# Value projection cut into pieces between the steps of attention, with keys projected ahead of queries

## The edit

The query, key and value projections are reordered: the 8 key tiles come first, then the 8 query tiles, and between query tiles 2 to 6 the key rows are transposed into PSUM banks 4 to 7 and copied by ScalarE into `vtok`, from where they are stored. Only value tile 0 is projected before attention. Value tile h (h of 1 to 7) is multiplied in three pieces of 9, 21 and 18 matmuls at the step ahead of head h's first and at its first two steps, then evacuated by VectorE, transposed by 6 transposes at the third step, and copied to `vtok` by ScalarE. The weights of value tiles 2 to 7 are split in attention as well. The value tiles take PSUM banks 6 and 7, so attention's transposes keep one bank (4) instead of two, and its outputs one (5) instead of two. Scores wait for the rotation of their own head's queries only. Sample pages 0 to 2 lie where the weights are, so their loads wait for the last value tiles; the values are stored in three parts, by heads. Two stage boundaries are gone.

```diff
-        kout = at("kout", [128, 2, D], f32, slots)
...
-        tails = at("tails", [128, 2, 5, 64], f32, slots + 24576)
-        ident_m = at("ident_m", [128, 128], bf16, slots + 24576 + 2560)
-        neg_m = at("neg_m", [128, 128], bf16, slots + 24576 + 2560 + 512)
+        gaps = [slots + 4 * KD * 512 + DT * 512, slots + 5 * KD * 512 + DT * 512]
+        tails = [at(f"tails{i}", [128, 5, 64], f32, gaps[i]) for i in range(2)]
+        ident_m = at("ident_m", [128, 128], bf16, gaps[0] + 1280)
+        neg_m = at("neg_m", [128, 128], bf16, gaps[1] + 1280)
+        assert 1280 + 256 <= (KD - DT) * 512
...
-        p_kv = two_tiles("kv", DT, win, OFF_QKV + D)
+        p_k = two_tiles("k", DT // 2, win, OFF_QKV + D)
+        p_v = two_tiles("v", DT // 2, win, OFF_QKV + 2 * D)
         p_wo = two_tiles("wo", DT // 2, ins["w_out"][0], 0, NMETA)
         p_a = Phase("pa", DT, DT, (win, ins["w_proj_a"][0]), 128, (OFF_GA, 0), c0=NMETA)
         p_b = Phase("pb", DT, DT, (win, ins["w_proj_b"][0]), 128, (OFF_GB, 0), c0=NMETA)
-        order = [up1, down1, p_xm, p_om, p_a, p_q, p_kv, p_b, p_wo, up2, down2]
+        order = [up1, down1, p_xm, p_om, p_a, p_k, p_q, p_v, p_b, p_wo, up2, down2]
...
+        KROWS = {2: (0, 1), 3: (2,), 4: (3,), 5: (4,), 6: (5,)}
...
-            "rotary": ["d" if kind == "k" else "a" for kind, _ in ROTARY],
+            "rotary": ["a"] * 6,
...
-        SLOTS = [i % 5 for i in range(13)] + [3, 4, 0]
+        SLOTS = [3, 0, 1, 2, 4] * 3 + [3]
...
+        V_PARTS = {-1: ((0, 0, 3),), 0: ((0, 3, DT), (1, 0, 2)), 1: ((1, 2, DT),)}
+        def v_at(g):
+            return [(h, g - step(h, 0)) for h in range(1, HD) if -1 <= g - step(h, 0) <= 2]
+        def split_at(g):
+            return [h for h in range(2, HD) if g == step(h - 1, 1)]
+        V_STORES = ((0, 4), (4, 3), (7, 1))
...
+            for n in range(2 * DT):
+                p, t, _ = rotated(n)
+                load(sp, p, t // 2, t % 2)
+                if n >= 2:
+                    exchange(n - 2)
+                if n >= DT + 4:
+                    store_k(n - DT - 4)
+            for h in range(2):
+                load(sp, p_v, 0, h)
+                exchange(2 * DT - 2 + h)
+                store_k(4 + h)
+            for h in range(2, 4):
+                load(sp, p_v, h // 2, h % 2)
...
+            def store_v(part):
+                h0, n_ = V_STORES[part]
+                more(sp, vtok_ready, h0 + n_)
+                for i, (t0, n) in enumerate(BLOCKS):
+                    dst = v_prompt[0, 0, t0:t0 + n] if i < 5 else v_sample[0].rearrange("b t h d -> (b t) h d")
+                    sp.dma_start(dst[:, h0:h0 + n_, :].rearrange("t h d -> t (h d)"),
+                                 vtok[0:n, i, 128 * h0:128 * (h0 + n_)]).then_inc(stored, 16)
...
+            for h in range(4, HD - 1):
+                load(sp, p_v, h // 2, h % 2)
             for i, (is_v, b) in enumerate(PAGES):
+                if i == 1:
+                    store_v(0)
+                    load(sp, p_v, HD // 2 - 1, 1)
+                    for s in range(2):
+                        sp.wait_ge(lo_done[s], p_v.before + p_v.n)
+                if i == 2:
+                    sp.wait_ge(mm_done[0], p_v.before + p_v.n)
+                if i == 3:
+                    store_v(1)
+                    sp.wait_ge(mm_done[1], p_v.before + p_v.n)
+                if i == 4:
+                    store_v(2)
                 if i == 14:
                     for s in range(2):
                         sp.dma_start(b_raw[s][:, :, :], panel(p_b.w[s], 0, DT, p_b.col[s])).then_inc(loaded[s], 16)
-                if i == 3:
+                if i == 0:
                     more(sp, own_ready, 1)
-                if i in (3, 4):
-                    sp.wait_ge(s_full, ITEMS.index((4 * (i - 3) + 3, 3)) + 1)
+                if i in (0, 4):
+                    sp.wait_ge(s_full, step(4 * (SLOTS[i] - 3) + 3, 3) + 1)
...
-            pair(p_q, (xn, xn))
-            pair(p_kv, (xn, xn))
-            end(pe, pe_stage)
-            pe.wait_ge(rot_ready, 2 * DT)
-            pe.wait_ge(evac[0], p_kv.ev0 + p_kv.n)
-            for n, (kind, i) in enumerate(ROTARY, first_job["rotary"]):
-                if ring_bank(n) == 2 or kind == "v":
-                    pe.wait_ge(evac[1], p_kv.ev0 + p_kv.n)
-                ring_free(pe, n)
-                (t0, nt), tile = BLOCKS[i], 2 * DT if kind == "v" else DT
-                transpose8(n, lambda f: qkv[:, tile + f, t0:t0 + nt], nt)
-            end(pe, pe_stage)
+            pair(p_k, (xn, xn))
+            def k_rows(i):
+                t0, nt = BLOCKS[i]
+                b = krows_bank(i)
+                if i == 0:
+                    pe.wait_ge(rot_ready, DT)
+                if i >= 2:
+                    ring_done(pe, kr(i - 2))
+                for f in range(DT):
+                    mm = transpose(ps[0:nt, b + f // 4, 128 * (f % 4):128 * (f % 4) + 128], qkv[:, DT + f, t0:t0 + nt], 128)
+                mm.then_inc(ring_full, 1)
+            for t in range(DT):
+                pe.wait_ge(evac[t % 2], t // 2 + p_q.ev0)
+                product(pe, p_q, t // 2, t % 2, 2 * (t % 2), xn_hi, xn_lo)
+                for i in KROWS.get(t, ()):
+                    k_rows(i)
+            def v_part(h, half, k0, k1):
+                if half == 0 and k0 == 0:
+                    pe.wait_ge(lo_done[h % 2], p_v.before + h // 2 + 1)
+                    if h >= 1:
+                        more(pe, vtok_ready, h)
+                cols = slice(half * H2, half * H2 + H2)
+                for k in range(k0, k1):
+                    for a, (w, x) in enumerate(((w_hi, xn_hi), (w_hi, xn_lo), (w_lo, xn_hi))):
+                        mm = pe.matmul(ps[:, 6 + half, 0:H2], w[h % 2][:, k, :], x[:, k, cols],
+                                       start=k == 0 and a == 0, stop=k == DT - 1 and a == 2)
+                if half == 1 and k1 == DT:
+                    mm.then_inc(mm_done[h % 2], 1)
+            def v_rows(h):
+                pe.wait_ge(evac[h % 2], p_v.ev0 + h // 2 + 1)
+                for blk, (t0, nt) in enumerate(BLOCKS):
+                    c0 = 128 * (blk % 4)
+                    mm = transpose(ps[0:nt, 6 + blk // 4, c0:c0 + 128], t2[h % 2][:, t0:t0 + nt], 128)
+                mm.then_inc(vt_full.sem, 1)
+            def between(g):
+                if g == 1:
+                    v_rows(0)
+                for h, n in v_at(g):
+                    if n == 2:
+                        v_rows(h)
+                        continue
+                    for half, k0, k1 in V_PARTS[n]:
+                        v_part(h, half, k0, k1)
+            ring_done(pe, kr(5))
+            v_part(0, 0, 0, DT)
+            v_part(0, 1, 0, DT)
...
+                if i == 0:
+                    pe.wait_ge(rot_ready, DT + h + 1)
...
-                if g >= 2:
-                    pe.wait_ge(at_ready, g - 1)
-                elif g == 0:
-                    banks_free(4)
+                if g >= 1:
+                    pe.wait_ge(at_ready, g)
...
-                if i % 2 == 0 and h >= 1:
-                    pe.wait_ge(o_ready, 2 * h - 1 + i // 2)
-                if g == 0:
-                    banks_free(6)
+                if i == 0:
+                    more(pe, vtok_ready, h + 1)
+                if i % 2 == 0 and g >= 1:
+                    pe.wait_ge(o_ready, 2 * h + i // 2)
                 q0 = 128 * i
                 nq = 128
                 if i == 3:
                     nq = 144
                     pe.wait_ge(tail_in, h + 1)
-                c0 = (q0 + 256) % 512
+                c0 = 128 * (i % 2)
...
+                between(g)
...
-            plain(p_q)
-            plain(p_kv)
-            end(act, act_stage)
+            plain(p_k)
+            for t in range(DT):
+                split_hi(act, *((p_q, t // 2 + 1) if t + 2 < DT else (p_v, 0)), t % 2)
+                for i in KROWS.get(t, ()):
+                    nt = BLOCKS[i][1]
+                    act.wait_ge(ring_full, kr(i) + 1)
+                    copy(vtok[0:nt, i, :], wide(krows_bank(i), nt, D)).then_inc(ring_act, 1)
...
+            def v_copy(h):
+                more(act, vt_full, h + 1)
+                if h == 0:
+                    act.wait_ge(st_k, 16 * len(BLOCKS))
+                cols = slice(128 * h, 128 * h + 128)
+                copy(vtok[:, 0:4, cols], ps[:, 6, :].rearrange("p (b n) -> p b n", b=4))
+                copy(vtok[0:32, 4:6, cols], ps[0:32, 7, 0:256].rearrange("p (b n) -> p b n", b=2)).then_inc(vtok_ready.sem, 1)
...
+                for h, n in v_at(g):
+                    if n == 2:
+                        v_copy(h)
...
+                for h in split_at(g):
+                    split_hi(act, p_v, h // 2, h % 2)
...
+            for n in range(2 * DT):
+                p, t, i = rotated(n)
+                j, s = t // 2, t % 2
+                v.wait_ge(mm_done[s], j + (p.before + 1))
+                if p is p_q:
```

(141 more changed lines are left out.)

## What the kernel has to compute

```python
    h = rmsnorm(x, mix_norm)
    xm, om, i_pre, f_pre, qd, kd, vd, g_a, g_b = split_columns(h @ w_in)
    ...
    qd = partial_rope(qd.reshape(B, T, NH_D, 2, DH_D), pos)
    kd = partial_rope(kd.reshape(B, T, NH_D, 2, DH_D), pos)
    vd = vd.reshape(B, T, NH_D, DV_D)

def diff_attention(q, k, v, q_pos, k_pos, lam, lambda_init, subln):
    s = jnp.einsum("bqhmd,bkhmd->bhmqk", q, k) * (DH_D ** -0.5)
    s = jnp.where(k_pos[None, :] <= q_pos[:, None], s, -jnp.inf)
    p = jax.nn.softmax(s, axis=-1)
    a = p[:, :, 0] - lam * p[:, :, 1]
    o = jnp.einsum("bhqk,bkhv->bqhv", a, v)
    return rmsnorm(o, subln) * (1.0 - lambda_init)
    ...
    new_state = (kd.reshape(B, T, NH_D, DK_D), vd, C_new, n_new, m_new, conv_new)
```

## Baseline

| what | value |
|---|---|
| median of three runs | 1619.62 us |
| time of the profiled execution | 1618.32 us |
| its span | 1616.5 us |
| PE busy over the span | 1570.4 us (97%) |
| DVE busy over the span | 1019.6 us (63%) |
| ACT busy over the span | 686.8 us (42%) |
| 840 to 936 us, key and value projection: PE, DVE, ACT busy | 96.0, 62.3, 16.8 us of 96 |
| 936 to 947 us, transposes into rows: PE, DVE, ACT busy | 10.7, 6.9, 5.1 us of 11 |
| 966 to 984 us, in prompt attention: PE, DVE, ACT busy | 17.4, 16.7, 14.6 us of 18 |
| 1020 to 1088 us, sample attention: PE, DVE, ACT busy | 63.0, 47.9, 43.1 us of 68 |
| granted TensorE clock in all these stretches | 1.00 |

### Profiler output for the unedited kernel

One profiled execution on the slowest core, in us unless ns is written; L12 is line 12 of the kernel. 1 busy time (PEld: TensorE's weight loads), 2 busy tenths in 40 slices (PEclk: granted clock), 3 DMA queues, 4 the chain that ended last, 5 costly groups with the idle time before them and its releaser, 6 DMA issues.

```text
span 1616.5 us, 29922 instructions
## 1 busy us (share of the span) xinstructions
PE 1570.4 (97%) x12266; PEld 1487.9 (92%) x12266; DVE 1019.6 (63%) x1675; ACT 686.8 (42%) x1125; POOL 4.5 (0%) x20
## 2 busy tenths in 40 slices
PE   8999999999999989999999999999998999999997
PEld 8899999999988668999999976679998999999997
DVE  5888888443782445643336689674458988886333
ACT  5555546222332434522211257572246555555222
POOL 0000000000000000000000000000000000000000
PEclk9999999999999999999999999999999999999999
DMA  6233333332322661233333250553322333323321
GB/s 151 79 105 105 87 97 94 95 86 67 82 78 57 236 218 48 77 87 85 105 93 94 76 193 27 191 175 91 91 79 79 105 105 105 105 79 108 90 78 68
DMA packets 246829, 164.64 MB, mean 102 GB/s; under 512 B 8350, under 2 KB 229779, under 8 KB 246714
## 3 DMA queue, kind: packets, MB, share of 16 engines
q1 hardware_dynamic: 246424, 162.46, 34.7%
q10 hardware_dynamic: 290, 0.57, 0.1%
HBM read 145.43 MB, written 16.42 MB: 100 GB/s over the span
## 4 chain that ended last, share of the span: by engine, by line
PE 85%; DVE 6%; ACT 4%; DMA 2%; issue 2%; SPq 1%; DVEq 0%; ACTq 0%
PE ps L461 41%; PE ps L985 25%; PE ps L941 3%; PE ps L1334 2%; PE ps L1298 1%; PE ps L1485 1%; PE ps L1128 1%; PE ps L1177 1%; PE ps L1610 1%; PE ps L1383 1%; PE ps L1540 1%; PE ps L444 1%; DVE small L3166 1%; PE ps L1654 1%; DMA Cb<-in_state_C 1%
## 5 line engine op out<-in xcount | busy, mean ns | idle before, releaser
L428 ACT ACTIVATE w_hi<-raw 128x1024 fp32r<-128x1024 f32 (+1 forms) x110 | 126.6, 1152 | 411.6 <-PE ps L461 395.3
L461 PE MATMUL ps<-xn_hi,w_hi 128*128 128x272 f32 (+1 forms) x848 | 245.7, 290 | 0.7 <-issue 0.7
L461 PE MATMUL ps<-xn_hi,w_lo 128*128 128x272 f32 (+1 forms) x848 | 246.1, 290 | 0.0
L461 PE MATMUL ps<-xn_lo,w_hi 128*128 128x272 f32 (+1 forms) x848 | 245.1, 289 | 0.0
L432 DVE TENSOR_TENSOR w_lo<-raw,w_hi 128x1024 fp32r<-128x1024 f32 (+1 forms) x110 | 147.3, 1340 | 154.7 <-ACT w_hi L428 154.5
L461 PE MATMUL ps<-h_hi,w_hi 128*128 128x280 f32 (+1 forms) x572 | 166.0, 290 | 0.0
L461 PE MATMUL ps<-h_hi,w_lo 128*128 128x280 f32 (+1 forms) x572 | 165.8, 290 | 0.0
L461 PE MATMUL ps<-h_lo,w_hi 128*128 128x280 f32 (+1 forms) x572 | 165.2, 289 | 0.0
L461 PEld LDWEIGHTS ps<-xn_hi,w_hi 128*128 128x128 f32 x848 | 159.9, 189 | 1.4 <-issue 1.3
L461 PEld LDWEIGHTS ps<-xn_hi,w_lo 128*128 128x128 f32 x848 | 159.8, 188 | 0.0
L461 PEld LDWEIGHTS ps<-xn_lo,w_hi 128*128 128x128 f32 x848 | 159.3, 188 | 0.0
(11 more groups left out here) (514 smaller groups left out, 3871.0 us busy)
## 6 DMA issues: line engine op xcount, KB each, us to landing
raw<-in_w_in SPq DMA_DIRECT2D x55, 512.0 KB, 3.7
rawg<-in_ffn_w_gate SPq DMA_DIRECT2D x44, 512.0 KB, 3.9
rawu<-in_ffn_w_up SPq DMA_DIRECT2D x44, 512.0 KB, 5.2
raw<-in_ffn_w_down SPq DMA_DIRECT2D x32, 704.0 KB, 4.7
Cb<-in_state_C SPq DMA_DIRECT2D x32, 256.0 KB, 3.8
out<-Cb SPq DMA_DIRECT2D x32, 256.0 KB, 2.9
pages<-in_cache_k SPq DMA_DIRECT2D x16, 512.0 KB, 4.2
pages<-in_cache_v SPq DMA_DIRECT2D x16, 512.0 KB, 4.7
```

The lines of the kernel that those rows point to most:

```text
L428: act.activation(w_hi[s][:, 0:p.nk, :], raw[s][:, 0:p.nk, :], ACT.Copy).then_inc(hi_done[s], 1)
L461: mm = pe.matmul(ps[:, bank + half, 0:p.half], w[s][:, k, :], x[:, i, cols], start=first and k == 0 and a == 0, stop=last and k == p.nk - ...
```

## A guess before measuring

VectorE was taken to bound prompt attention before, PE after at 13.1 us a head: 9.5 + 6 x 13.1 + 2 + 18.5 gives about 109 us, ending at 1008 instead of 1020. With 2 to 3 us taken off the gain: 1610 us, between 1603 and 1617.

## On the chip

The kernel needs nearly the same time, 0.19% more.

The changed kernel takes 1622.56 us (median of 20 runs, 1619.47 to 1627.42) where the kernel before takes 1619.6 us (median of 20 runs beside it). The ratio is 1.0019 with a 95% interval of 1.0011 to 1.0027: about 3 us slower, where 10 us faster was forecast.

The account below looks back on a forecast made before the run.

Parts of the forecast that it names:

- 1.6 us free: Prompt attention before the change: PE's free time for each head, beside about 6.3 us of its own work in 7.95 us.
- 15 to 20 us: Prompt attention before the change: PE's free time over the stage's 73 us, pipeline fill and drain included.
- PE's own work for a head is about 6.3 us: Prompt attention: outputs 2.6, transposes 1.1, scores and masks about 2.6 us of PE work in each 7.95 us head.
- The outputs: Prompt attention: PE's output work for a head, taken as 20.9/8 = 2.6 us.
- Scores and masks: Prompt attention: about 2.6 us of PE work a head, estimated from score bursts of 0.70 to 1.06 us less latency.
- The claim that VectorE sets the pace: Prompt attention before the change: VectorE, busy 16.7 of 18 us, with its round trips sets the 7.95 us head.
- 2 to 3 us off: Changed prompt attention: allowance of 2 to 3 us for steps where VectorE or a single bank holds PE.
- Attention's start: Joint into prompt attention: it starts near 899 us instead of 947.3.
- the price of a value tile: Value projection: one value tile costs 6.13 us of PE, from (936.1 - 844.2)/15.
- that VectorE and ScalarE would fit under TensorE: Changed attention: VectorE's 7.4 plus about 0.74 and 1.2 us, ScalarE's about 8.7, fit under PE's 13.1 us a head.
- Sample attention kept its length: Sample attention: expected to keep its 68 us, since its first pages still land before it begins.
- The way to slower that I named: Changed attention: pieces push back scores, 7.95 and 6.8 us add up, sample attention starts 6 us late: 1626 us; slower 0.12.

## Review

### Why the prediction was wrong

**The main cause: in prompt attention TensorE was the bound before the change, so the value pieces found no gap.** The prediction took 7.95 us a head for VectorE's pace, with 6.3 us of TensorE work in it and 1.6 us free. In fact TensorE worked for 7.66 us and waited for 0.29. Over the whole of attention it was busy for 67.4 of 72.98 us, so about 5.6 us were free, fill and drain included, where 15 to 20 us had been counted (kernel before; us, busy us of PE, PEld, DVE, ACT, POOL, granted clock, DMA share, GB/s):

```profile
947.30:1020.28 72.98, 67.39 (x500) 45.75 (x501) 63.46 (x141) 54.96 (x185) 4.30 (x16) 1.00 0.31 107
```

Nor did the pieces fill those: TensorE's listed waits in attention come to 5.2 us in the kernel before and to 5.4 us in the changed one. Two runs of the kernel before show that TensorE was the bound. With VectorE's scaling of the second softmax map left out, and 12 us of its busy time gone with it, the kernel took 1618.38 us against 1619.43 (ratio 0.9996, interval 0.9986 to 1.0006), and a head still took 7.95 us. With 8.6 us of transposes added on TensorE alone it took 1626.15 us, 7 us more, and a head took 8.71 us, with no wait left in it. In the changed kernel a head takes 14.72 us, which is 7.95 plus the 6.8 us that the pieces and their transposes cost. What left the stretch ahead of attention came back inside it, and 3 us more: first scores 49.65 us sooner, attention 52.74 us longer.

**The step that failed: "PE's own work for a head is about 6.3 us".** The outputs were put at 2.6 us by their weight loads' busy time; start to start they take 3.08, with the small ones behind them. Scores and masks were put at 2.6 us, by taking a latency off every score burst; start to start the scores take 2.98 us and the masks about 0.5. Nothing may be taken off: 7.66 us and the 1.07 us of added transposes make 8.73, and that head took 8.71. The transposes' 1.1 us were right. The 1.4 us missed for each head are nearly the whole of the free time that was forecast. The claim that VectorE sets the pace rested on its 16.7 busy us of 18; TensorE had 17.4 in the same stretch, and I had put that down to recorded latency. Most of it was work.

A page of the Trainium skill, "Perfetto Trace Analysis", section "Identifying the Most-Contended Engine", says to judge TensorE's headroom by the busy share of its weight loads, or by the share of peak arithmetic reached, and not by the busy share of its matmuls. The arithmetic share was not worked out here. On the weight loads the trace disagrees in this stage: they were busy for 11.97 of 18 us (66%), which looks like a third free, matmuls for 17.42 (97%), and the added transposes showed that nearly nothing was free. The gap on the weight-load row behind the scores grows with their columns (0.33, 0.55 and 0.76 us for 256, 384 and 512), and the added transposes did not fit into it. So the advice given with the profile before, to go by the weight loads, misleads in this stage.

**The 3 us on top: the joint into attention.** The prediction had taken "2 to 3 us off" for steps where VectorE or a single bank holds TensorE, and nothing for a slower clock. After the last query tile, VectorE had to split the next weights, rotate two tiles and only then evacuate the first value tile; TensorE stood for 1.83 us with the first scores done, and behind that the granted clock fell (0.87 in the stretch with the wait, 0.77 in the four microseconds after it, with 0.50 from 903 to 905 us, that is, 1.2 and not 2.4 GHz), so that 16 matmuls took 1.91 us where they take 1.10 at full clock. With the last query tile's exchange and rotation left out, the wait was 0.40 us, the clock there stayed at 1.00, and the kernel took 1619.36 us (ratio to the kernel before 1.0001, interval 0.9992 to 1.0010). Over all runs the mean granted clock was 0.9962 before, 0.9942 changed and 0.9959 with that rotation left out; 0.0020 of 1621 us is 3.2 us. So most of the loss goes with the clock. The Trainium skill, "TensorE: Matmul & The Clock Gate", section "HAM oscillation — how this bites in real kernels", describes idle gaps of TensorE that bring its clock down, in a case with waits of 3 to 5 us. The trace agrees at the joint, with a gap of only 1.83 us and the dip behind it, but not everywhere: a wait of 1.73 us in sample attention, which is in all six traces, was followed by a dip in the changed kernel's execution alone.

How the 3.2 us divide is known for one pair of executions only. Attention was 3.2 us shorter without the rotation: 0.5 us less waiting at the joint, about 1.4 us from the clock there, and 1.3 us from the clock at the end of attention, where the changed kernel's execution had a dip (0.57 between 1018 and 1022 us) and the other had none. That the wait at the joint brings on the dip behind it fits all three traces with the new order: the one with the wait has the dip, the two without it have none. What brought on the dip at the end stays open, as the wait of 1.4 us ahead of it was there in both.

**What was ruled out.** The single PSUM bank for the outputs did cost a wait of 1.4 us at the end of attention; with the last head's outputs and transposes spread over two banks more, that wait went, 0.8 us of waiting for VectorE took its place, and the kernel took 1619.49 us, no less than without it. The pieces' own waits inside a head are small: 0.53 us at most in front of a head's value rows, where each head had 0.3 us of waiting before.

**What was right.** Attention's start (899 forecast, 897.65 measured), the price of a value tile (6.13 forecast, 6.16 measured), the transposes, and that VectorE and ScalarE would fit under TensorE. Sample attention kept its length but for 1.6 us, which the clock accounts for (below). The way to slower that I named, that "7.95 and 6.8 us add up in each head", is what happened, but not for the reason given: the pieces did push back scores (VectorE's waits for the masks of the longest ones rose from 2.7 to 7.2 us), but the two terms add up because TensorE had no gap, and sample attention was not held for 6 us by late stores and pages. I had given it too little weight.

### What to carry to other kernels

Before work is moved into an engine's gaps, add up that engine's bursts in one period of the pipeline from start to start, with nothing subtracted; what is left is the gap. Two engines over 90% busy in one stage are two candidates for the bound. Taking work off one and adding work to the other are two small runs that decide between them. Moving work between two stages that the same engine bounds brings nothing, and a new joint can cost a wait and, behind it, a slower TensorE, as it did here.

### What was not expected of the hardware

A dip of the granted clock doesn't follow from a gap alone. In the kernel before, TensorE was busy for 5.60 of 8 us between 948 and 956 us, with five waits of 0.3 to 0.6 us, and the clock stayed at 1.00; in the changed kernel it was busy for 3.83 of 6 us between 898 and 904 us, and the clock fell. Between 900 and 904 us the changed kernel and the one without the last rotation were busy for nearly the same time, 2.62 and 2.67 of 4 us; the clock was 0.80 in the first and 1.00 in the second. In sample attention both kernels have one four-microsecond stretch with 2.27 us of busy TensorE (1072 to 1076 before, 1074 to 1078 after), with the same wait of 1.73 us for VectorE in it. In the kernel before, the clock stayed up behind it; in the changed one it fell to 0.72 between 1078 and 1084 us, which accounts for the 1.6 us that this stage took longer in that execution (6 x 0.28 = 1.7):

```profile
1074.00:1078.00 4.00, 2.27 (x37) 1.50 (x29) 3.66 (x9) 2.73 (x8) 0.00 (x0) 1.00 0.00 0
1078.00:1084.00 6.00, 6.00 (x51) 3.95 (x50) 3.43 (x6) 1.14 (x2) 0.00 (x0) 0.72 0.01 3
```

The traces of the four kernels of the experiments have this wait too, with the clock at 1.00 behind it. What decides isn't shown here. So an effect of the clock is better read from the mean of many runs than from the dips of one execution.
